# Index scores, norm sums and value turns placed between the mixers' input projections, with the projection tiles in another order

### What does this kernel compute?

```python
x = x + 0.5 * swiglu(rmsnorm(x, ffn1_norm[l]), ...)
h = rmsnorm(x, mix_norm[l])
# l == 0: h @ w_in; l == 1: w_in with 16 more columns, p_mv
p_a, p_b, p_c = _split(h @ w_in[l], (A_IN, B_IN, C_IN))          # 1280, 1096, 1024 columns
r, k, v, w_lo, a_lo, g_lo = _split(shift_lerp(p_a, rwkv_mu[l]), A_SLAB)   # 384, 384, 384, 32, 32, 64
# rwkv7_mixer, ahead of its recurrence
w = -softplus(-(w0 + tanh(w_lo) @ w2)) - 0.5
a = sigmoid(a0 + a_lo @ a2)
g = sigmoid(g_lo) @ g2
kk = heads(k * k_k)
kk = kk / maximum(norm(kk, axis=-1), 1e-12)
k = k * (1.0 + (a - 1.0) * k_a)
# layer 1: v = v + (v_first - v) * sigmoid(v0 + shift_lerp(p_mv) @ v2)
# dsa_mixer, the index scores of blocks of 128 queries, 8 heads of 64
rel = relu(einsum('bqhd,bsd->bqhs', iq_b, ik))
score = einsum('bqh,bqhs->bqs', iw_b, rel)
score = where(visible, score, -inf)       # then top-k of the keys
# retention_mixer: q and k are rotated, v is used as it is, the gate goes through silu
```

### What does the change do?

The 27 projection units come in a new order (index heads and keys first, then the low-rank tile, the key tiles, the retention mixer, the r tiles, the v tiles, and last the four tiles that need nothing but an eviction). Between units, in banks 6 and 7, TensorE now makes the 24 index scores in 12 pairs (after positions 8 to 19), three sums of squares over heads (after 21 and 23) and the value turns (after 25). ScalarE makes the relus, the sigmoids of the low-rank inputs, the squares and the roots there, VectorE the adds of the scores and full-size reciprocals (512 columns each, where the prepare stage had one of 24 columns and spread it back with 24 small matmuls). The low-rank weights are loaded there too, and GpSimd makes the score tiles and the reset mask. The prepare stage keeps the low-rank matmuls, now each signalled by itself and in two sets of banks, and the elementwise work of the recurrence's inputs.

```diff
...
+MIX_ORDER = [*range(4, 9), 26, *range(20, 23), *range(9, 20), *range(23, 26), *range(4)]
...
-    return [weights[u] for u in range(27)]
+    return [weights[u] for u in MIX_ORDER]
...
+    m.relu = [*m.mid, *[m.work[:, 6 + j, 0:SEQ] for j in range(2)]]
...
-    NO, NV, NR, GATE, TURN, INDEX = 15, 2, 10, 13, 17, 8
...
+    place_of = {unit: p for p, unit in enumerate(MIX_ORDER)}
+    VALUES, SHIFTED = place_of[NO], [unit - NO - NV for unit in MIX_ORDER if unit >= NO + NV]
+    INDEXED, SCORED, SUMMED, TURNED = place_of[INDEX] + 2, place_of[INDEX] + 4, 21, 25
...
+    inverse = [m.wide[:, c * SEQ:(c + 1) * SEQ] for c in range(C)]
+    mv, mv_pad = m.wide[:, C * SEQ:(C + 1) * SEQ], m.acc
...
-                sp.dma_start(m.keys[:, 0:2 * SEQ], d["ret_turn"]).then_inc(s["turn_loaded"], 16)
+                sp.dma_start(turn, d["ret_turn"]).then_inc(s["turn_loaded"], 16)
+                sp.wait_ge(s["unit_done"], parts[-1].u)
+                sp.dma_start(lo_w, d["rwkv_lo"][parts[-1].layer]).then_inc(s["lo_w_loaded"], 16)
...
-                st.load_all(sp, 4 if carried else 1, parts[-1].u, turn_constants)
+                st.load_all(sp, 4 if carried else 1, parts[-1].u + 6, turn_constants)
...
+            def index_weights(part):
+                pe.wait_ge(s["index_moved"], 2)
+                pe.wait_ge(s["std_ready"], part.p + 1)
+                for n in range(SEQ // P):
+                    last = nc.tensor.transpose(m.ps[:, 6, n * 8:(n + 1) * 8], m.other[0:8, NO, n * P:(n + 1) * P],
+                                               m.ident[0:8, 0:8])
+                last.then_inc(s["iw_psum"], 1)
+
+            def score(i):
+                b, h = heads[i]
+                n = (b + 1) * QB
+                if i >= 2:
+                    pe.wait_ge(s["rel_out"], i - 1)
+                else:
+                    pe.wait_ge(s["iw_ready"], 1)
+                nc.tensor.matmul(m.ps[:, 6 + h % 2, 0:n], m.other[half(h), 4 + h // 2, b * QB:n],
+                                 m.other[half(h), INDEX, 0:n], start=True, stop=True).then_inc(s["rel_psum"], 1)
+
+            def head_sums(c):
+                pe.wait_ge(s["sq_ready"], c + 1)
+                nc.tensor.matmul(m.ps[:, 6 + c % 2, :], m.head_ones, inverse[c], start=True, stop=True).then_inc(
+                    s["ss_psum"], 1)
+
+            def turn_values():
+                pe.wait_ge(s["ss_read"], C)
+                pe.wait_ge(s["emptied"], VALUES + NV)
+                for n in range(SEQ // P):
+                    for f in range(NV):
+                        at = n % 2 * 256 + f * P
+                        last = nc.tensor.transpose(m.ps[:, 6 + n // 2, at:at + P],
+                                                   m.values[f][:, n * P:(n + 1) * P], m.ident[:, :])
+                last.then_inc(s["v_psum"], 1)
 
...
-                    pe.wait_ge(s["emptied"], N)
-                    pe.wait_ge(s["std_ready"], part.p + 1)
-                    for n in range(SEQ // P):
-                        for f in range(NV):
-                            last = nc.tensor.transpose(m.ps[:, 4 + n, f * P:(f + 1) * P],
-                                                       m.values[f][:, n * P:(n + 1) * P], m.ident[:, :])
-                    last.then_inc(s["v_psum"], 1)
+                        if u == SCORED - 1:
+                            index_weights(part)
+                        elif SCORED <= u < SCORED + PAIRS:
+                            for n in range(2):
+                                score(2 * (u - SCORED) + n)
+                        elif u == SUMMED:
+                            pe.wait_ge(s["rel_out"], len(heads))
+                            for c in range(2):
+                                head_sums(c)
+                        elif u == SUMMED + 2:
+                            pe.wait_ge(s["ss_read"], 1)
+                            head_sums(2)
+                        elif u == TURNED:
+                            turn_values()
...
+            def positive(i):
+                b, h = heads[i]
+                n = (b + 1) * QB
+                act.wait_ge(s["rel_psum"], i + 1)
+                if i >= 4:
+                    act.wait_ge(s["added"], i - 3)
+                nc.scalar.activation(m.relu[h % 4][:, 0:n], m.ps[:, 6 + h % 2, 0:n], ACT.Relu).then_inc(s["rel_out"], 1)
...
+                        if SCORED < v <= SCORED + PAIRS:
+                            for n in range(2):
+                                positive(2 * (v - SCORED - 1) + n)
...
+                        if v == place_of[NO + NV + LOW] + 3:
+                            act.wait_ge(s["shifted"], 1)
+                            z = rwkv[:, LOW, :]
+                            nc.scalar.activation(z[0:32, :], z[0:32, :], ACT.Sigmoid, scale=2.0).then_inc(s["lo_opened"], 1)
+                            nc.scalar.activation(z[64:128, :], z[64:128, :], ACT.Sigmoid).then_inc(s["lo_ready"], 1)
...
+                        if place_of[GATE + 1] + 4 <= v < place_of[GATE + 1] + 4 + C:
+                            c = v - place_of[GATE + 1] - 4
+                            act.wait_ge(s["shifted"], c + 2)
+                            nc.scalar.activation(inverse[c], rwkv[:, C + c, :], ACT.Square,
+                                                 scale=m.col(f"rwkv_k_k{part.layer}", c)).then_inc(s["sq_ready"], 1)
+                    for c in range(C):
+                        act.wait_ge(s["ss_ready"], c + 1)
+                        nc.scalar.activation(inverse[c], inverse[c], ACT.Sqrt).then_inc(s["root_ready"], 1)
+
...
+        def _(pool):
+            if parts[-1].kind == "mix_in":
+                pool.wait_ge(s["unit_done"], parts[-1].u)
+                for i, b in enumerate((1, 2, 3)):
+                    nc.gpsimd.memset(ix.score[b], 0.0).then_inc(s["score_made"], 1)
+                    pool.wait_ge(s["score_made"], 2 * i + 1)
+                    diag = ix.score[b][:, b * QB:(b + 1) * QB]
+                    nc.gpsimd.affine_select(out=diag, in_=diag, compare_op=ALU.is_ge, fill=HIDDEN, base=0,
+                                            pattern=[[-1, QB]], channel_multiplier=1).then_inc(s["score_made"], 1)
+                pool.wait_ge(s["v_psum"], 1)
+                nc.gpsimd.memset(m.reset, 1.0).then_inc(s["reset"], 1)
+                pool.wait_ge(s["reset"], 1)
+                nc.gpsimd.memset(m.reset.rearrange("p (n c) -> p n c", c=HD)[:, :, 0:1], 0.0).then_inc(s["reset"], 1)
...
+            def add(i):
+                b, h = heads[i]
+                dve.wait_ge(s["rel_out"], i + 1)
+                if h:
+                    dve.wait_ge(s["added"], i)
+                else:
+                    dve.wait_ge(s["score_made"], 2 * b)
+                nc.vector.scalar_tensor_tensor(ix.score[b], m.relu[h % 4][:, 0:(b + 1) * QB],
+                                               ix.iw[:, b * IH + h:b * IH + h + 1], ix.score[b], ALU.mult,
+                                               ALU.add).then_inc(s["added"], 1)
...
+            def shift_value_rank():
+                src, mu = m.other[32:48, NO, :], COLS["rwkv_vres_mu"][0]
+                dve.wait_ge(s["index_moved"], 2)
+                own.then(nc.vector.memset(mv_pad[32:48, 0:1], 0.0))
+                own.then(nc.vector.tensor_copy(mv_pad[32:48, 1:SEQ], src[:, 0:SEQ - 1]))
+                own.wait()
+                own.then(nc.vector.tensor_tensor(mv[32:48, :], mv_pad[32:48, :], src, ALU.subtract))
+                own.wait()
+                nc.vector.scalar_tensor_tensor(mv[32:48, :], mv[32:48, :], m.vec[32:48, mu:mu + 1], src, ALU.mult,
+                                               ALU.add).then_inc(s["mv_ready"], 1)
+
+            def inverse_of_sums(c):
+                dve.wait_ge(s["ss_psum"], c + 1)
+                nc.vector.tensor_scalar(inverse[c], m.ps[:, 6 + c % 2, :], 1e-24, None, ALU.max).then_inc(s["ss_read"], 1)
+                dve.wait_ge(s["ss_read"], c + 1)
+                nc.vector.reciprocal(inverse[c], inverse[c]).then_inc(s["ss_ready"], 1)
...
                 elif part.kind == "mix_in":
-                    for j in range(4):
-                        own.then(nc.vector.memset(pads[j][:, 0:1], 0.0))
+                    for pad in pads:
+                        own.then(nc.vector.memset(pad[:, 0:1], 0.0))
                     own.wait()
-                    for v in range(N):
+                    for v, unit in enumerate(MIX_ORDER):
                         st.split_lo(dve, u + v + 4)
-                        r = v - NO - NV
+                        if v == TURNED + 1:
+                            dve.wait_ge(s["v_psum"], 1)
+                            nc.vector.tensor_copy(m.ret_v.rearrange("p (b n) f -> p b (n f)", b=2), m.ps[:, 6:8, :]).then_inc(
+                                s["v_ready"], 1)
+                        r = unit - NO - NV
+                        n = SHIFTED.index(r) if r >= 0 else 0
                         if r >= 0:
...
```

(164 more changed lines are left out.)

150 lines of the change are left out of this document (45 added, 105 removed).

### What did one profiled run look like?

One profiled execution on the slowest core, in us unless ns is written; L12 is line 12 of the kernel. 1 busy time (PEld: TensorE's weight loads), 2 busy tenths in 40 slices (PEclk: granted clock), 3 DMA queues, 4 the chain that ended last, 5 costly groups with the idle time before them and its releaser, 6 DMA issues. The chain is left out here.

```text
span 3819.8 us, 61754 instructions
## 1 busy us (share of the span) xinstructions
PE 3628.9 (95%) x26336; PEld 3140.8 (82%) x26336; DVE 2066.6 (54%) x3468; ACT 1411.4 (37%) x2261; POOL 83.0 (2%) x137
## 2 busy tenths in 40 slices
PE   8999999999999998999987899999999997889998
PEld 8999999788899997888866578888888865668886
DVE  6667654544576536443369564444443368664443
ACT  6744332544443324322233342323322233343321
POOL 0000000111000000000001000000000000000000
PEclk9999999999999998999988999999999987999999
DMA  3222232222222222333300023333333310013232
GB/s 131 78 94 89 89 94 85 68 68 76 70 78 89 90 88 81 99 95 104 99 21 3 22 85 101 96 96 98 99 95 104 99 43 2 23 56 99 94 96 75
DMA packets 86848, 303.21 MB, mean 79 GB/s; under 512 B 9632, under 2 KB 9760, under 8 KB 86320
## 3 DMA queue, kind: packets, MB, share of 16 engines
q1 hardware_dynamic: 86576, 299.28, 25.0%
HBM read 297.11 MB, written 2.13 MB: 78 GB/s over the span
## 5 line engine op out<-in xcount | busy, mean ns | idle before, releaser
L686 DVE TENSOR_TENSOR two_w_lo<-one_raw,two_w_hi 128x1024 fp32r<-128x1024 f32 (+1 forms) x334 | 400.7, 1200 | 793.4 <-ACT two_w_hi L678 790.4
L701 PE MATMUL psum<-two_x_hi,two_w_hi 128*128 128x512 f32 x1768 | 690.4, 391 | 1.1 <-DVE two_rows L1220 0.9
L701 PE MATMUL psum<-two_x_hi,two_w_lo 128*128 128x512 f32 x1768 | 687.9, 389 | 0.0
L701 PE MATMUL psum<-two_x_lo,two_w_hi 128*128 128x512 f32 x1768 | 687.9, 389 | 0.0
L678 ACT CAST two_w_hi<-one_raw 128x1024 fp32r<-128x1024 f32 (+1 forms) x334 | 342.2, 1026 | 832.8 <-PE psum L701 826.3
L1984 PE MATMUL psum<-one_x_hi,one_w_hi 128*128 128x264 f32 x1376 | 392.8, 285 | 7.3 <-DVE one_x_lo L786 7.0
L701 PEld LDWEIGHTS psum<-two_x_hi,two_w_hi 128*128 128x128 f32 x1768 | 331.9, 188 | 72.2 <-issue 1.4
L1984 PE MATMUL psum<-one_x_lo,one_w_hi 128*128 128x264 f32 x1376 | 390.5, 284 | 0.0
L1984 PE MATMUL psum<-one_x_hi,one_w_lo 128*128 128x264 f32 x1376 | 390.4, 284 | 0.0
L701 PEld LDWEIGHTS psum<-two_x_lo,two_w_hi 128*128 128x128 f32 x1768 | 331.9, 188 | 70.3 <-issue 1.4
L701 PEld LDWEIGHTS psum<-two_x_hi,two_w_lo 128*128 128x128 f32 x1768 | 331.9, 188 | 68.7
(11 more groups left out here) (510 smaller groups left out, 6713.2 us busy)
## 6 DMA issues: line engine op xcount, KB each, us to landing
one_raw<-in_swi_in SPq DMA_DIRECT2D x172, 512.0 KB, 3.6
one_raw<-in_ffn_in SPq DMA_DIRECT2D x88, 512.0 KB, 3.6
one_raw<-in_swi_out SPq DMA_DIRECT2D x64, 448.0 KB, 3.2
one_raw<-in_mix_in SPq DMA_DIRECT2D x54, 512.0 KB, 3.5
one_raw<-in_attn_w SPq DMA_DIRECT2D x32, 512.0 KB, 3.8
one_raw<-in_swi_out SPq DMA_DIRECT2D x32, 512.0 KB, 3.5
one_raw<-in_ffn_out SPq DMA_DIRECT2D x32, 448.0 KB, 3.2
one_raw<-in_lru_w SPq DMA_DIRECT2D x24, 512.0 KB, 5.2
```

The lines of the kernel that those rows point to most:

```text
L686: self.nc.vector.tensor_tensor(lo, self.m.raw[:, u % self.RAW, 0:self.cols(u)], hi.bitcast(FP32), ALU.subtract).then_inc(self.s["w_lo"], 1)
L701: last = self.nc.tensor.matmul(self.m.ps[:, bank, :], a[:, w], b[:, k0 + k, :], start=(start and k == 0 and q == 0), stop=(stop and k == n ...
```

### How long did it take before?

| what | us |
|---|---|
| median of three executions | 3819.56 (3819.36 to 3824.28) |
| the profiled execution, its own time | 3821.75 |
| span of its trace | 3819.8 |
| PE busy | 3628.9 (95%) |
| DVE busy | 2066.6 (54%) |
| ACT busy | 1411.4 (37%) |
| POOL busy | 83.0 (2%) |
| PE granted clock, mean | 0.971 |

### Did it help?

Faster: a run takes 1.2% less time than it did.

The changed kernel took 3775.93 us (median of four executions, 3771.24 to 3780.17); the kernel before took 3821.61 us in the same comparison. The ratio is 0.9881, with a 95% interval of 0.9869 to 0.9893: 45.7 us or 1.2% faster. The profiled execution spans 3772.6 us.

A forecast was written before the change was run, and what follows sets the result against it. It took TensorE to bound the projections and VectorE's chain the prepare stages. Savings of 69 and 5 us, together 74, less 34 landing on TensorE, leave 40 us: 3780 us, between 3764 and 3798.

The forecast's parts named there:

- The forecast for the four stages: Both projection and both prepare stages: 74 us saved less 34 us landing on TensorE leaves 40 us.
- Of the prepare stage only VectorE's own chain remains, 26 and 32 us.: Stage behind the projections: VectorE's remaining instructions set its length, 26 us instead of 59.8 (layer 0), 32 instead of 67.3 (layer 1).
- the 2.4 us set aside for start and end: Layer 1's prepare stage: some 2.4 us to start and end, counted within its 32 us.
- The projection ends 2.7 us sooner in each layer.: Projection's end: a plain eviction replaces shift, value turn and copy, 3126.8 instead of 3129.5; 5 us for both layers.
- What lands on TensorE costs 17 us a layer.: Projection stage: score pairs, three norm sums and turns make 15 us, 17 with switches; 34 for both layers.
- The 2 us set aside for switches: Projection stage, TensorE: switches raise the added work from 15 to 17 us a layer.
- VectorE rises to about 98 us in a projection and stays under TensorE.: Projection stage: adds, maxima and three reciprocals of 3.35 us each bring VectorE to about 98 us, still under TensorE.
- The strongest other way: Projection's middle units: each of 24 pairs holds TensorE 3.5 us, 84 us return instead of 34, kernel 3830 us; no separate chance.
- A pair of scores costs little more than one, since its two heads stand on the two halves of the 128 partitions.: Projection stage, TensorE: twelve pairs at 0.9 us each, estimated from two 384-column scores taking 0.92 us at full clock.

### Why was the prediction right?

The main cause of the 45.7 us: the short, low-clock stage behind the projections fell from 59.8 and 67.2 us to 25.9 and 30.3, 70.8 us less, while the two projection stages, which TensorE fills, grew by 14.7 us each. That is 41.4 us in the four edited stages. In the short stages VectorE, on which their chain runs, lost 40.0 us of work and 30.8 us of idle time; in the projections the work it took over hides under TensorE. The forecast for the four stages was 40 us, and 3780 us for the kernel; the kernel took 3775.9.

Taken apart by single changes, the 41.4 us are these. The 24 index scores per layer: leaving them out of the kernel before shortened its prepare stages by 33.4 us, leaving them out of the changed one shortened the projections by 27.3, so their move is worth 6.1. The key norms: put back, they cost 17.5 us in the prepare stages and freed 5.3 in the projections, so 12.2. The signals of the low-rank matmuls and their evictions, one for each instead of one for each tile: with waits for whole tiles and one set of banks the prepare stages took 16.8 us more and no projection less, and with one set of banks alone 0.4 us more, so 16.8. The projection stages, less the scores' 27.3 and the norms' 5.3, end 3.2 us sooner: 5.0 saved at their ends, less some 2 for the value turns, on which TensorE now works 1.0 us a layer between units. That leaves 3 us in the prepare stages, where weights' load (TensorE waited 1.0 and 1.7 us for it), sigmoids and masks stand. It was not taken apart, and it also holds what the parts do to each other: the scores were taken out of the kernel before, the norms and signals were put back into the changed one.

- **Of the prepare stage only VectorE's own chain remains, 26 and 32 us.** Right, at 25.9 and 30.3; in layer 1 the 2.4 us set aside for start and end were too much, 0.8 were needed. The sum was built from VectorE's instructions of the profile before, and that holds only if nothing is waited for; in layer 1 VectorE indeed waited 0.2 us inside the stage, where before it waited 7.9 us for evictions of low-rank tiles, 2.7 for the spread norms and 2.7 for relus. That it would not wait for evictions is a step the forecast took without a reason: it listed what leaves and did not name the signals, though they made more than the scores or the norms net. With waits for whole tiles the two stages took 32.1 and 41.0 us. In layer 0 VectorE still waited 1.2 us, and its first product took 1.2 us longer than in layer 1; with a start and end of 0.8 us instead of 2.4 the sum came out even so, which is luck.
- **The projection ends 2.7 us sooner in each layer.** It was 2.5: from the last eviction's start to the next stage 1.74 us instead of 4.24.
- **What lands on TensorE costs 17 us a layer.** Right as a sum: 14.7 us of growth and 2.5 us saved at the end make 17.2. Its main term was too small: twelve pairs were put at 10.8 us and cost 13.1 by the units' periods (0.88, 1.09 and 1.30 us each for 256, 384 and 512 columns), 13.6 with the index weights' turn. The 2 us set aside for switches covered that.
- **VectorE rises to about 98 us in a projection and stays under TensorE.** Right: 98.8 and 100.7 us, and TensorE, busy for 158.6 of 160.5 us, waited for none of it. The strongest other way, that each pair would hold TensorE for 3.5 us, did not happen: the largest was 1.30.
- **A pair of scores costs little more than one, since its two heads stand on the two halves of the 128 partitions.** The forecast took this from the time of a pair before. With both heads of a pair on the same 64 partitions a 512-column pair took 1.98 us instead of 1.13 and the projections grew by 7.4 us each (one execution). Those 14.9 us would have been a third of the gain. The Trainium skill, "TensorEngine Tiling (Array Packing)", Key Properties, says that different tiles can run their matmuls in parallel; this trace agrees, with 1.13 against 1.98 us.
- **The rest, 45.7 less 41.4,** is no part of the mechanism that a run shows. Stretches with unchanged code were 5.8 us shorter in the changed kernel's profile, but over eight profiles the first of them ranged from 1811.7 to 1819.8 us.

### What carries over to other kernels?

When work moves from a half-empty stage onto the engine that fills another one, price both sides: here 33.4 us of scores came back as 27.3. The largest single part, 16.8 us, came from waiting for each low-rank matmul and each eviction by itself, so that evictions, the next tile's matmuls and VectorE overlap, and it needed no second set of PSUM banks. No run tried it alone in the kernel before, where VectorE waited 4.2 and 7.9 us for the last evictions of tiles. To size a stage after such a change, add up the instructions that stay on its busiest engine and then look for each wait that must be gone for that sum to hold.

### What did the hardware show beside this?

In layer 0's prepare stage the first key product took 1.98 us, in layer 1's 0.75, with the same shape; in layer 0 GpSimd copied 1536 columns at that time (1.46 us), in layer 1 it did nothing. The timeline of the changed kernel at the start of prepare 0:

```profile
1975.54 1.46 POOL L2508 COPY v_first<-two_low 128x1536 f32<-128x1536 f32 x1 [6.61 <-SPq L84]
1975.56 1.98 DVE L2514 SCALAR_TENSOR_TENSOR two_ring<-two_low,vectors,two_wide 128x512 f32<-128x512 f32 x1 [1.19 <-PEq L87]
```

And at the start of prepare 1, the first product by itself:

```profile
3121.81 0.75 DVE L2514 SCALAR_TENSOR_TENSOR two_ring<-two_low,vectors,two_wide 128x512 f32<-128x512 f32 x1 [1.08 <-PEq L87]
```

The Trainium skill, "GPSIMD Engine Reference", section "1. Specifications", lists the SBUF interfaces as shared with VectorE, with contention for VectorE instructions in a 2-port perf mode or with two SBUF inputs; this product has two. The trace agrees, by about 1.2 us for one product; no run moved the copy away.

The granted clock was 1.00 in both projections and 0.59 and 0.58 in the prepare stages, mostly the lower of its two levels (1.2 GHz of 2.4). TensorE had been full until the barrier and was busy for 20.0 of 30.3 us in layer 1's prepare stage. There the clock was 1.00 in the first microsecond and 0.50 in the third. The first two 512-column low-rank matmuls, side by side, still took 1.13 us; the same two in the second tile of the run with one signal per tile, at 0.50, took 2.08. In the kernel before, 12 of layer 1's 24 scores ran at 0.50, the next ten at 1.00 and the last two at 0.54; between the units all run at the full clock. A pair of 384 columns took 1.65 us at 0.50 and 0.92 at 1.00.
